# GpSimd adds the eight tiles of a piece ahead of the layer norm's mean, for five of eight pieces

## The edit

For pieces 0 and 2 of the first inner norm and pieces 0, 1 and 2 of the second, GpSimd adds the eight tiles of the piece in seven dependent additions, each waiting for VectorE's sum of its tile. TensorE then multiplies the one summed tile by the same matrix. The other three means stay as they were. In the first norm GpSimd sums piece 0 ahead of the first two low parts of the next stage's weights, and piece 2 between the second and the third. In the second norm the first four low parts of the feed-forward's weights are taken between the sums. Two summed tiles are kept, in a free part of SBUF.

```diff
--- before.py
+++ after.py
@@ -205,8 +205,11 @@
 
 
 
-    def __init__(self, c, name, banks, eps, work):
+    def __init__(self, c, name, banks, eps, work, sum_at, summed):
+        self.summed = summed
         self.c, self.name, self.banks, self.eps_value = c, name, banks, eps
+        self.acc = c.at(sum_at, f"{name}_acc", [P, 2, PW])
+        self.acc_done = c.sem(f"{name}_acc")
         place = Region(c, c.NORM, c.LAST_NORM)
         sb = lambda n, s: place.take(f"{name}_{n}", s)
         self.ones, self.gamma, self.beta, self.eps = sb("ones", [P, P]), sb("gamma", [P, KD]), sb("beta", [P, KD]), sb("eps", [P, 1])
@@ -234,6 +237,11 @@
         pe.wait_ge(self.ones_set, 2)
         if n >= 2:
             pe.wait_ge(self.sd_done, n - 1)
+        if n in self.summed:
+            i = self.summed.index(n)
+            pe.wait_ge(self.acc_done, (KD - 1) * (i + 1))
+            pe.matmul(self.bank(n), self.ones[:], self.acc[:, i % 2, :], start=True, stop=True).then_inc(self.mean_mm, 1)
+            return
         for k in range(KD):
             mm = pe.matmul(self.bank(n), self.ones[:], self.cols(self.c.y, n, k, k + 1)[:, 0, :], start=k == 0, stop=k == KD - 1)
         mm.then_inc(self.mean_mm, 1)
@@ -286,6 +294,19 @@
             self.shift(act, n, q)
             self.head(act, n, q)
 
+
+    def tile_sum(self, pool, n, tiles_done, before):
+
+        i = self.summed.index(n)
+        if i >= 2:
+            pool.wait_ge(self.mean_mm, self.summed[i - 2] + 1)
+        acc = self.acc[:, i % 2, :]
+        y = [self.cols(self.c.y, n, k, k + 1)[:, 0, :] for k in range(KD)]
+        for k in range(1, KD):
+            pool.wait_ge(tiles_done, before + KD * n + k + 1)
+            if k > 1:
+                pool.wait_ge(self.acc_done, (KD - 1) * i + k - 1)
+            pool.tensor_tensor(acc, y[0] if k == 1 else acc, y[k], ALU.add).then_inc(self.acc_done, 1)
 
     def constants(self, pool):
         pool.memset(self.ones[:], 1.0 / D).then_inc(self.ones_set, 1)
@@ -878,7 +899,7 @@
 
     f = Ffn(c, st, dram, "ffn1")
     ld = Load(c, dram, [[f.ps[4], f.ps[5]], [f.ps[6], f.ps[7]]])
-    norm = Norm(c, "ln1", (f.ps[5], f.ps[7]), 4.0 * LN_EPS, Region(c, c.RING, c.RING + 8192))
+    norm = Norm(c, "ln1", (f.ps[5], f.ps[7]), 4.0 * LN_EPS, Region(c, c.RING, c.RING + 8192), c.SPARE - 8 * PW, (0, 2))
     L = f.LAST
 
     @block.sync
@@ -899,6 +920,7 @@
         f.pool_start(pool)
         f.pool_middle(pool)
         norm.constants(pool)
+        norm.tile_sum(pool, 0, f.y_done, 32 * L)
 
     @block.tensor
     def _(pe):
@@ -1711,6 +1733,7 @@
         pool.wait_ge(f.wlo_done, f.weights(f.LAST, f.OPERANDS))
         pr.split_lo(pool, 0)
         pr.split_lo(pool, 1)
+        norm.tile_sum(pool, 2, f.y_done, 32 * f.LAST)
         pr.split_lo(pool, 2)
         pr.split_lo(pool, 3)
         for n in range(4, NTL):
@@ -2670,7 +2693,7 @@
     ln = LastNorm(c, dram, "ln3")
     f = ln.f = Ffn(c, st, dram, "ffn2")
     ps, ps_dn = [f.ps[0:2], f.ps[2:4]], f.ps[4:8]
-    norm = Norm(c, "ln2", f.ps[6:8], LN_EPS, None)
+    norm = Norm(c, "ln2", f.ps[6:8], LN_EPS, None, c.RING + 5 * 4096, (0, 1, 2))
     L = f.LAST
     PAIRS = KD // 2
     TURNS = [10, 12, 18, 21, 26, 30]
@@ -2884,8 +2907,11 @@
                 norm.constants(pool)
                 ln.constants(pool)
 
-        for idx in range(4):
-            f.plain_split_rest(pool, idx)
+        for n in norm.summed:
+            norm.tile_sum(pool, n, y_done, DOWNS * (PAIRS - 1))
+            if n < 2:
+                f.plain_split_rest(pool, 2 * n)
+                f.plain_split_rest(pool, 2 * n + 1)
         f.pool_start(pool)
         f.pool_middle(pool)
         for t in ln.SCALED:
```

## The computation

```python
def layer_norm(x, g, b):
    xf = x.astype(jnp.float32)
    mu = jnp.mean(xf, -1, keepdims=True)
    var = jnp.mean(jnp.square(xf - mu), -1, keepdims=True)
    y = (xf - mu) * lax.rsqrt(var + LN_EPS)
    return (y * g.astype(jnp.float32) + b.astype(jnp.float32)).astype(x.dtype)

def ffn_step(h, g, b, wg, wu, wd):
    return layer_norm(ALPHA * h + 0.5 * swiglu(h, wg, wu, wd), g, b)
...
def mixer_output(h, oa, orec, gates, gn, wa, wb, wo, ln_g, ln_b):
    ...
    return layer_norm(ALPHA * h + mixed, ln_g, ln_b)
```

## Baseline

| | before |
|---|---|
| device time, median of 3 runs | 2631.19 us |
| lowest and highest run | 2622.23, 2634.53 us |
| profiled execution, span | 2631.0 us |
| PE (TensorE matmul) busy | 2531.8 us (96%), 18852 instructions |
| DVE (VectorE) busy | 1543.8 us (59%) |
| ACT (ScalarE) busy | 977.1 us (37%) |
| POOL (GpSimd) busy | 747.2 us (28%), 526 instructions |

### Its profile

How to read it: one execution, slowest core, us unless ns; L and a number is a source line. 1 busy time by engine, 2 the same in 40 slices (tenths; PEclk the granted TensorE clock), 3 DMA queues, 4 the chain that set the end, 5 groups by cost and what they waited for, 6 DMA issues and landing times. The chain is left out here.

```text
span 2631.0 us, 51593 instructions
## 1 busy us (share of the span) xinstructions
PE 2531.8 (96%) x18852; PEld 2482.8 (94%) x18852; DVE 1543.8 (59%) x3476; ACT 977.1 (37%) x1957; POOL 747.2 (28%) x526
## 2 busy tenths in 40 slices
PE   8999999999999999999989987999999999999995
PEld 8999999999989999999987877999899999999995
DVE  5444444444464899999546575556744444444446
ACT  5333333333354653222534574113633333333333
POOL 3433333333311122122201221221143333333334
PEclk9999999999999999999989899999999999999998
DMA  3111111111222112232130002431011111111121
GB/s 115 49 48 48 48 48 48 48 48 48 67 67 57 29 41 74 90 98 92 58 101 1 9 1 87 138 99 34 17 49 49 48 48 48 48 48 48 48 64 67
DMA packets 150366, 149.37 MB, mean 57 GB/s; under 512 B 20785, under 2 KB 137105, under 8 KB 150241
## 3 DMA queue, kind: packets, MB, share of 16 engines
q1 hardware_dynamic: 146784, 134.48, 16.8%
q10 hardware_dynamic: 3456, 13.17, 1.2%
HBM read 123.82 MB, written 23.79 MB: 56 GB/s over the span
## 5 line engine op out<-in xcount | busy, mean ns | idle before, releaser
L611 PE MATMUL ffn_ps<-ffn_xh,ffn_wh 128*128 128x268 f32 x2240 | 640.0, 286 | 0.0
L612 PE MATMUL ffn_ps<-ffn_xl,ffn_wh 128*128 128x268 f32 x2240 | 639.8, 286 | 0.0
L613 PE MATMUL ffn_ps<-ffn_xh,ffn_wl 128*128 128x268 f32 x2240 | 639.8, 286 | 0.0
L459 POOL TENSOR_TENSOR ffn_wl<-ffn_raw,ffn_wh 128x512 fp32r<-128x512 f32 x240 | 304.3, 1291 | 510.4 <-ACT ffn_wh L455 510.4
L611 PEld LDWEIGHTS ffn_ps<-ffn_xh,ffn_wh 128*128 128x128 f32 x2240 | 422.0, 188 | 0.0
L612 PEld LDWEIGHTS ffn_ps<-ffn_xl,ffn_wh 128*128 128x128 f32 x2240 | 421.4, 188 | 0.0
L613 PEld LDWEIGHTS ffn_ps<-ffn_xh,ffn_wl 128*128 128x128 f32 x2240 | 421.2, 188 | 0.0
L72 PE MATMUL ffn_ps<-ffn_hid_hi,ffn_wh 128*128 128x268 f32 x1408 | 405.6, 288 | 0.4 <-DVE y L727 0.3
L73 PE MATMUL ffn_ps<-ffn_hid_lo,ffn_wh 128*128 128x268 f32 x1408 | 404.2, 287 | 0.0
L74 PE MATMUL ffn_ps<-ffn_hid_hi,ffn_wl 128*128 128x268 f32 x1408 | 402.5, 286 | 0.0
L731 DVE TENSOR_TENSOR y<-y,ffn_ps 128x268 f32<-128x268 f32 x640 | 265.7, 431 | 144.4 <-PE ffn_ps L74 143.8
(11 more groups left out here) (349 smaller groups left out, 4594.2 us busy)
## 6 DMA issues: line engine op xcount, KB each, us to landing
ffn_raw<-in_ffn_wu SPq DMA_DIRECT2D x22, 1024.0 KB, 5.4
ffn_raw_dn<-in_ffn_wd SPq DMA_DIRECT2D x22, 1024.0 KB, 4.9
ffn_raw<-in_ffn_wg SPq DMA_DIRECT2D x20, 1024.0 KB, 5.3
ixp_raw<-in_w_in SPq DMA_DIRECT2D x39, 512.0 KB, 3.8
spill<-y ACTq DMA_DIRECT2D x24, 536.0 KB, 2.7
mo_sig<-spill SPq DMA_DIRECT2D x64, 134.0 KB, 3.3
y_spill<-y SPq DMA_DIRECT2D x4, 1072.0 KB, 5.7
y<-y_spill SPq DMA_DIRECT2D x4, 1072.0 KB, 9.5
```

The lines of the kernel that those rows point to most:

```text
L459: pool.tensor_tensor(self.operand(self.w_lo, idx, idx >= 14), self.source(idx), self.operand(self.w_hi, idx, idx >= 14).bitcast(F32), ALU. ...
L611: pe.matmul(out, hi[:, k, :], x_hi[:, k, :], start=k == 0 and o in (0, 1, 2), stop=False, skip_group_check=True)
L612: pe.matmul(out, hi[:, k, :], x_lo[:, k, :], start=False, stop=False, skip_group_check=True)
L613: mm = pe.matmul(out, lo[:, k, :], x_hi[:, k, :], start=False, stop=k == 3, skip_group_check=True)
```

## On the chip

New time over old: 1.0035, so close to no change.

| | before | after |
|---|---|---|
| device time, median of 20 runs | 2629.49 us | 2641.69 us |
| lowest and highest run | 2622.23, 2644.80 us | 2628.55, 2649.48 us |
| profiled execution, span | 2631.0 us | 2640.1 us |

The ratio is 1.0035, with a 95% interval of 1.0019 to 1.0051: the change made the kernel slower by about a third of a per cent. The runs of both kernels lie in two groups, before the change ten from 2622.2 to 2627.8 us and ten from 2631.2 us up, after it six from 2628.6 to 2629.6 us (granted clock 0.981 to 0.982) and fourteen from 2639.2 to 2649.5 us (0.973 to 0.977), so a median also depends on how many runs fall in each. Each trace is of one execution; the two compared here took 2631.0 and 2640.1 us.

A forecast was written before the change was run, and what follows sets the result against it. It held that TensorE, busy 96% of the span, does not always bound where three engines pass work to each other. Gains of 0.7, 0.2 and 2.6 us summed to 3.5 us, giving 2627.7 us, between 2618 and 2636 us.

The forecast's parts named there:

- the half per cent that it held likeliest: Whole kernel: a change within 0.5% either way, given chance 0.86; faster beyond that 0.10, slower 0.04.
- That the five means do not all bound: Both inner norms: at most 15 us of TensorE work goes, and only 3.5 us of it comes back as time.
- The step for piece 0 of the second norm: Second norm, piece 0: summed tile ready before it is asked for, VectorE's 2.26 us stand goes; 2.6 us gained.
- That what is not gained becomes only waiting: The five changed means: most of TensorE's 3.0 us saved per mean turns into waiting.
- one clause with no price: Whole kernel: the granted clock could move a little either way as TensorE waits more; no size given.
- That piece 0 of the first norm would gain 0.7 us: First norm, piece 0: GpSimd's seven additions take 5.3 us; the mean ends near 731.3 instead of 732.0.
- That piece 2 of the first norm would gain 0.2 us: First norm, piece 2: the mean already waits 1.73 us for VectorE, which then runs without a gap; 0.2 us gained.
- strongest way to slower: Three pieces: 21 GpSimd additions of 0.68 us hold up VectorE, 14 us less 3.3 us, giving 2642 us.
- That the rest stays as it was: Outside the changed means: no gain or loss was counted; the sum holds only the norms' 3.5 us.

## Afterwards

### Why the prediction was wrong

The prediction was 2627.7 us, between 2618 and 2636 us; it is 2641.69 us. The change of 0.35% is within the half per cent that it held likeliest, but has the other sign and lies outside the range. The main cause: TensorE was given less to do in stretches where it had to wait for other engines anyway, so it stood for three to five microseconds at a time, and behind these stands it ran in part at half its clock, which cost 6.5 us in the trace; the weight work that the sums on GpSimd pushed back collided with VectorE, 2.4 us more; and only 2.4 us were gained. In the two traces the norms grew by 6.4 us (5.1 and 1.3), in these parts:

| part | us, after less before |
|---|---|
| first norm, piece 0: clock at 0.57 behind a stand of 3.07 us | +1.3 |
| first norm, piece 2: VectorE's steps slowed by GpSimd | +2.4 |
| first norm, piece 2: clock at 0.71 to 0.72 in the squares' matmuls | +1.5 |
| second norm, piece 0: VectorE's wait for the mean gone | -2.4 |
| second norm, piece 1: clock at 0.58 behind a stand of 3.8 us | +1.3 |
| second norm, piece 2: clock at 0.5 behind a stand of 5.3 us | +2.4 |

These are lengths between VectorE's steps in the two traces, rounded, so the rows add up to 6.5; the 6.4 us are 0.24%, inside the measured 0.19 to 0.51%.

**That the five means do not all bound: right.** Of 15 us of TensorE's work at most 2.4 us came back as time. The step for piece 0 of the second norm, forecast at 2.6 us though VectorE had stood only 2.26 us for this mean, measured 2.4 us, alone and with the others.

**That what is not gained becomes only waiting: wrong, and the costliest step.** The prediction took a wait of TensorE as free where another engine bounds, and put the clock into one clause with no price. A stand is free only if the clock survives it. With TensorE still multiplying seven of the eight tiles ahead of the wait, in the same kernel, the second norm took 80.66 us, as before (80.65), where the changed kernel took 81.99, and the clock read 1.00 in the first norm where it had read 0.57 and 0.71. That kernel loses nothing to the clock in the two norms and gains nothing either, as VectorE waits 2.27 us for the mean of piece 0 again. The stand alone does not decide it. Counted at the weight load that ends it, a stand of 3.1 us at piece 0 of the first norm was followed by a fall of the clock in two of three traces, stands of 3.8 and 5.3 us at pieces 1 and 2 of the second norm in both traces that have them, and the stand of 2.2 us at piece 2 there in one of six, the one with GpSimd's sum for piece 0 of the second norm alone, where it cost 1.6 of the 2.4 us gained. The Trainium skill, page TensorE: Matmul & The Clock Gate, section "What's actually happening", says that the throttled clock is the default and that activity releases it; the trace agrees, with 0.57 right behind the stand at piece 0 (732 to 736) and 1.00 once TensorE had worked on (736 to 740). It says there too that the point of the change varies; the traces agree: behind the stand at piece 2 of the first norm, 3.6 us in both, the clock read lowest from 764 to 772 in the changed kernel (0.71) and from 760 to 764 with the first norm's sums alone (0.67).

**That piece 0 of the first norm would gain 0.7 us: wrong.** An addition was sized at 0.68 us, from a longer operation, and seven at 5.3 us. They took 6.15 us, 0.88 us each with handover. VectorE's subtraction came 0.04 us earlier than before, and then the clock took 1.3 us.

**That piece 2 of the first norm would gain 0.2 us: wrong.** The prediction looked at VectorE's steps there and not at what GpSimd would be doing beside them. The sum pushed two weight subtractions of GpSimd back by about 11 us, beside VectorE's subtraction of two SBUF tiles, which went from 1.27 to 3.45 us; one scaling went from 1.27 to 1.48. That is the 2.4 us, and it came in all three kernels with this order, also in the one whose clock stayed at 1.00. With the weight work ahead of the sum instead, the subtraction took 1.82 us, but the seven additions then met VectorE's steps and took 9.7 in place of 6.15 us, and TensorE stood 9 us for them. The subtraction of the mean, which has one operand in PSUM, took 1.27 us at 731.92 beside the same kind of GpSimd work (4.72 us from 731.00), no longer than alone. The Trainium skill, page GPSIMD Engine Reference, section "1. Specifications", says that GpSimd's SBUF interfaces are shared with VectorE, with contention for VectorE instructions with two SBUF inputs. The traces agree: 3.45 us with two such inputs, 1.27 us with one.

The prediction named this mechanism as its strongest way to slower, 2642 us, with additions that hold up VectorE for 14 us. That time comes out close by accident: VectorE was held up for 2.4 us, mostly by the weight work and not by the additions, and the larger loss was the clock's.

**That the rest stays as it was: not settled.** The sum of the forecast has no term for it. Between the norms the instructions are the same in all eight traces, yet this stretch took from 986.5 to 999.7 us, 996.3 before and 999.7 after. The granted clock over most of it goes with it:

```profile
810.00:1780.00 970.00, 922.87 (x6205) 891.88 (x6204) 692.40 (x1811) 390.75 (x775) 185.98 (x111) 0.96 0.21 64
```

is the window of the kernel before, and with one sum in the second norm alone it is

```profile
810.00:1780.00 970.00, 921.99 (x6285) 894.01 (x6284) 697.46 (x1822) 393.56 (x779) 191.84 (x113) 0.98 0.21 64
```

where the stretch took 986.5 us. Up to 1200 us the clock read 1.00 in both; from 1200 to 1600, in the mixers, it read 0.92 before and 0.95 with the one sum. This makes the two groups of runs after the change, some 12 us apart, plausible. Whether the change itself makes the lower clock there more frequent (14 of its 20 runs lie in the upper group, 10 of 20 before) was not tried and stays open. So does the whole time of the kernel in which TensorE keeps at work: its median of 2636.69 us lies 9.2 us over that of the kernel before run beside it, and its norms, 2.3 us longer, don't explain that.

### What to carry to other kernels

Work taken from an engine that waits for others in the same stretch is not saved: first find which engine bounds each piece, and move only the work that somebody stands for (here one of five sums, worth 2.4 us). When TensorE loses work, price the stand that results, clock included; matmuls that end before the wait does kept the clock up in the second norm, but where they came ahead of a mean that VectorE stood for they also took back the 2.4 us. When GpSimd gets work, list what VectorE does from SBUF beside it, and where the work that GpSimd had there goes.

### What the runs showed of the hardware

- A dependent chain of GpSimd additions of 128x268 float32 ran at 0.88 us each beside VectorE sums that read PSUM and, at the end, an idle VectorE, and at 1.4 us each beside VectorE steps with both inputs in SBUF (seven in 6.15 and in 9.7 us).
- VectorE's subtraction of two SBUF tiles of 128x1072 took 1.27 us alone, 1.82 us beside such additions and 3.45 us beside GpSimd's subtraction of 128x1024.
- One and the same stretch of about 990 us varied by 13 us between traces, with a granted clock of 0.96 over most of it in the trace where it took 996.3 us and 0.98 where it took 986.5 us.
- Behind one and the same stand of TensorE, counted at the weight load that ends it, the clock fell in one trace and not in another: behind 3.1 us in two of three, behind 2.2 us ahead of the second norm's third variance in one of six (0.60 from 1834 to 1838), behind 5.3 us in two of two.
